# Gate and up weights of an expert side by side in each row of the weight buffer

### What does this kernel compute?

```python
def _hier_moe(xn, wg, bg, we, be, w1, w3, w2):
    ...
    h = jax.nn.silu(jnp.einsum('td,edf->tef', xt, w1)) * jnp.einsum('td,edf->tef', xt, w3)
    h = h * gates[:, :, None].astype(h.dtype)
    y = jnp.einsum('tef,efd->td', h, w2)
    return y.reshape(B, L, D).astype(xn.dtype)
```

### Which lines change?

A slot kept w1 and w3 of an expert one after the other in each partition: 8 rows of 256 elements of w1, then 8 rows of w3. Now it keeps, for each of the 8 rows k, the 256 elements of w1 and then the 256 of w3. The matmul of `up` reads the same 512 elements for each k, now contiguous, where they were two runs of 256. The loads of w1 and w3 read the same DRAM bytes, 8 KB in one run for each partition, and write them as eight runs of 1 KB, 2 KB apart, where they wrote one run of 8 KB. Sizes, order, waits and the number of instructions stay.

```diff
-        W13 = [s[:, 0:4096].rearrange("p (w k f) -> p w k f", w=2, k=KD) for s in (SLOT0, SLOT1, WCF, GYF)]
+        W13 = [s[:, 0:4096].rearrange("p (k f) -> p k f", k=KD) for s in (SLOT0, SLOT1, WCF, GYF)]
...
-        W13_KEPT = XNF[:, 0:4096].rearrange("p (w k f) -> p w k f", w=2, k=KD)
+        W13_KEPT = XNF[:, 0:4096].rearrange("p (k f) -> p k f", k=KD)
...
                 for half, w in enumerate((exp_w1, exp_w3)):
-                    sp.dma_start(w13[:, half, :, :],
+                    sp.dma_start(w13[:, :, half * FE:(half + 1) * FE],
                                  w[0, e].rearrange("(p k) f -> p k f", k=KD)).then_inc(s_w13[slot], 16)
...
-                        ins = pe.matmul(PS[2 + p][at:at + CAP, :], XGT[p][:, k, at:at + CAP], weights[two][0][:, :, k, :],
+                        ins = pe.matmul(PS[2 + p][at:at + CAP, :], XGT[p][:, k, at:at + CAP], weights[two][0][:, k, :],
                                         start=(k == 0), stop=(k == KD - 1), tile_position=(0, at), skip_group_check=True)
```

### What does the profiler show before the change?

The page is one execution under the profiler, slowest core; times in us unless marked ns, Lnnn a source line. Parts: engine busy times, 40 slices in busy tenths (PEclk is TensorE's granted clock), DMA queues, the critical chain, the costliest instruction groups (busy, mean ns, idle before and its releaser), DMA issues. The chain is left out here.

```text
span 626.8 us, 6560 instructions
## 1 busy us (share of the span) xinstructions
PE 510.4 (81%) x2320; PEld 297.0 (47%) x2320; DVE 229.6 (37%) x519; ACT 142.7 (23%) x267; POOL 80.3 (13%) x129
## 2 busy tenths in 40 slices
PE   2999999999999997999944995969595959599700
PEld 2788888546888873354533332323232323133200
DVE  1274112196679657523372111111111202011167
ACT  6220124640343645221010010100000000001233
POOL 4100000010022111100002011111111020201114
PEclk9999999999999997999965997979798978889955
DMA  8603030313035152910085899999999999968363
GB/s 275 195 2 135 0 135 0 135 37 136 0 112 204 46 165 96 382 59 33 33 339 212 346 419 422 420 420 415 422 400 420 415 419 406 420 260 363 118 275 136
DMA packets 33150, 144.62 MB, mean 231 GB/s; under 512 B 6489, under 2 KB 6661, under 8 KB 20320
## 3 DMA queue, kind: packets, MB, share of 16 engines
q1 hardware_dynamic: 22264, 100.57, 40.7%
q10 hardware_dynamic: 3888, 28.31, 11.0%
q0 software_dynamic: 6976, 15.44, 7.4%
HBM read 137.49 MB, written 15.10 MB: 243 GB/s over the span
## 5 line engine op out<-in xcount | busy, mean ns | idle before, releaser
L1390 PE MATMUL ps<-XNT,WC 128*128 128x260 f32 x640 | 145.0, 386 | 1.2 <-PE ps L1390 0.6
L1390 PEld LDWEIGHTS ps<-XNT,WC 128*128 128x128 f32 x640 | 121.9, 192 | 23.4 <-issue 4.0
L1629 PE MATMUL ps<-WC,XRC 128*64 128x512 f32 x128 | 65.0, 666 | 0.8 <-DMA GY<-in_exp_w 0.8
L1629 PE MATMUL ps<-GY,XRC 128*64 128x512 f32 x128 | 65.0, 667 | 0.0
L1617 PE MATMUL ps<-IDENT,T 128*128 128x128 f32 x128 | 24.3, 351 | 48.1 <-DMA T<-xn_rows,GIDX 46.8
L1551 PE MATMUL ps<-WC,GY 128*128 128x512 f32 x128 | 58.8, 612 | 0.9 <-DVE GY L1184 0.4
L1629 PE MATMUL ps<-SLOT,XRC 128*64 128x512 f32 x240 | 58.0, 607 | 0.4 <-DMA SLOT<-in_exp_w 0.4
L1294 DVE TENSOR_TENSOR XRC<-ps,XRC 128x256 f32<-128x256 f32 x16 | 6.8, 424 | 111.0 <-ACT XRC L810 111.0
L810 ACT ACTIVATE XRC<-ps 128x256 f32<-128x256 f32 x16 | 6.1, 383 | 175.4 <-PE ps L1629 175.4
L1289 DVE TENSOR_TENSOR XRC<-ps,G 128x512 f32<-128x512 f32 x32 | 20.6, 686 | 65.0 <-PE ps L1617 65.0
L1617 PEld LDWEIGHTS ps<-IDENT,T 128*128 128x128 f32 x128 | 20.4, 206 | 49.9 <-issue 48.0
(11 more groups left out here) (273 smaller groups left out, 593.2 us busy)
## 6 DMA issues: line engine op xcount, KB each, us to landing
SLOT<-in_exp_w SPq DMA_DIRECT2D x32, 1024.0 KB, 17.6
WC<-in_exp_w SPq DMA_DIRECT2D x18, 1024.0 KB, 8.0
GY<-in_exp_w SPq DMA_DIRECT2D x16, 1024.0 KB, 16.3
WC<-in_exp_w ACTq DMA_DIRECT2D x14, 1024.0 KB, 10.3
SLOT<-in_exp_w ACTq DMA_DIRECT2D x13, 1024.0 KB, 10.0
WC<-in_w_in SPq DMA_DIRECT2D x6, 2048.0 KB, 9.0
WC<-in_w_out SPq DMA_DIRECT2D x2, 2048.0 KB, 8.0
X<-in_x_prompt SPq DMA_DIRECT2D x4, 512.0 KB, 5.6
```

Source lines behind the costliest of these rows:

```text
L1390: ins = pe.matmul(ps[:, 0:HALF], WC[:, j % 2, k, m * P:(m + 1) * P], XNT[:, k, hf * HALF:(hf + 1) * HALF], start=(k == 0), stop=(k == KD - 1))
L1629: ins = pe.matmul(PS[2 + p][at:at + CAP, :], XGT[p][:, k, at:at + CAP], weights[two][0][:, :, k, :], start=(k == 0), stop=(k == KD - 1), t ...
```

### How fast was the old version?

| | before |
| --- | --- |
| median of 3 runs | 626.99 us (625.54 to 628.63) |
| profiled execution: time, span | 628.63 us, 626.8 us |
| TensorE (PE) busy | 510.4 us, 81% of the span |
| VectorE (DVE) busy | 229.6 us, 37% |
| ScalarE (ACT) busy | 142.7 us, 23% |
| GpSimd (POOL) busy | 80.3 us, 13% |
| DMA | 144.62 MB in 33150 packets, mean 231 GB/s |
| packets under 512 B, under 2 KB, under 8 KB | 6489, 6661, 20320 |

### Faster or slower?

New time over old: 1.0533, so slower.

| | before | changed |
| --- | --- | --- |
| median time | 627.55 us (625.54 to 628.63, 4 runs) | 661.67 us (661.12 to 662.04, 4 runs) |
| ratio, 95% interval | | 1.0533 (1.0500 to 1.0565) |
| span of the profiled execution | 626.8 us | 656.5 us |
| DMA packets | 33150 | 90494 |
| mean granted TensorE clock | 0.907 | 0.880 |

What follows compares the result with a forecast made beforehand. The prediction took DMA transfers to bound the expert loop. TensorE gains nothing; 1 KB packets add at most about 32 us, of which it took some two thirds, 21 us, giving 648 us, range 627 to 673.

Steps and rivals of the forecast that it cites:

- What bounds the loop: In the expert loop transfers set the pace: DMA engines busy throughout at 421 and 422 GB/s, TensorE 13.31 and 12.75 of 20 us.
- TensorE gains nothing: In the up-projection matmul, one run of 512 columns instead of two of 256 brings nothing; two runs already take 592 ns.
- Packets of 1 KB, and their price: Gate and up weight loads go in 1 KB packets instead of 8 KB, 47 ns each, at 347 GB/s instead of 421.
- upper bound of 32 us: Weight loads in the saturated stretch, about 60 of 64, cost at most about 32 us more at 347 GB/s.
- The discount: On the weight loads' added time, some two thirds of at most about 32 us was taken: 21 us.
- the 2 KB stretch: Input weights' loads with 2 KB runs, 386 GB/s with engines just as busy; the nearest row for pricing 1 KB packets.
- Writes cut at no cost, and smaller turns for the gathers: In the weight loads, 8 KB reads stay, cut writes cost nothing, gathers pass sooner: 626 us; chance of within 0.5% 0.25.

### Why the direction was right and the size came from a discount too many

**The main cause.** The expert loop lasts as long as the DMA engines need to bring in the weights, and the change cuts each 8 KB run of w1 and w3 into runs of 1 KB. Where nothing else is in flight, these loads move 348 GB/s with the engines full; the 8 KB runs of the loop, with the gathers' 4 KB among them, had moved 421. The 64 loads of 1.05 MB, 67.1 MB, take 193 us at the one rate and 159 us at the other, 34 us more. Eight of them are asked for before the loop, by 320 us; the 56 others move 58.7 MB, 169 us against 139, so that the rate explains about 29 us of the 34.1 measured (the two profiled spans are 29.7 us apart). With only the DRAM side of the loads cut into 1 KB runs, and SBUF layout and matmul as before, the kernel took 660.43 us and the same ratio, 1.0533. With only the matmul changed to one contiguous run it took 626.49 us, ratio 1.0001. In these two kernels the weight rows are not paired as the reference asks; the sizes and waits are those of before.

**What bounds the loop: right.** The prediction had the transfers set the pace. The engines were full before (share 1.02) and stay full (1.06 to 1.07 over 20 us), while TensorE is as busy as before, 510 us, in a longer span.

**TensorE gains nothing: right.** Its matmul with w1 and w3 takes 592 ns at the median with two runs of 256 and with one of 512, and the run with that edit alone shows no time off.

**Packets of 1 KB, and their price: right at full size.** From 85 ns for 2 KB and 311 ns for 8 KB the prediction worked out 47 ns and 347 GB/s; the trace has 48 ns and 348 GB/s. Its upper bound of 32 us, for 60 of the 64 loads, was within 2.1 us of the measured 34.1. It counted four loads too many for the full stretch; with 56 the same sum gives 30 us, so that the bound came this near partly by luck.

**The discount: wrong.** The prediction then took two thirds of its own sum, 21 us, on the grounds that the 2 KB stretch it had read held a ramp and strided reads of DRAM, so that a part of the price was not the packet's. That is the term that was mis-sized, 21 us where 34.1 was measured, and it put the forecast at 648 us for 661.67. With w1 and w3 themselves in runs of 2 KB, full stretches moved 387 and 388 GB/s, against the 386 of the stretch it distrusted; and reads cut in DRAM cost just what writes cut in SBUF cost. The stretch had been a fair sample.

**Writes cut at no cost, and smaller turns for the gathers: the first did not happen, the second did and bought nothing.** The prediction's strongest rival had the engines still read 8 KB at a time and the gathers come through sooner. The packets are of 1 KB. The median from issue to landing of a gather fell from 13.1 to 8.2 us and TensorE's wait for it from 46.8 to 12.7 us. It went with the size of the packets of w1 and w3: 10.1 us beside 4 KB and 8.7 beside 2 KB, but 15.2 us with runs of 512 B, which are recorded as packets of 8 KB again. The wait for w1 and w3 rose by more, from 0.8 to 66.7 us on one slot and from 0.4 to 2.4 on others. The three waits sum to 48.0 us before and 81.8 after, 33.8 more, near the time lost; it is rough bookkeeping, since the profiled spans differ by 29.7 us only. That what the gathers gained was paid by the weights is read from these sums; no run shows it alone.

**The fixed part of the price.** Eight packets of 1 KB at 48 ns take 384 ns where one of 8 KB takes 309, 24% more. The Trainium skill, page "DMA: Bandwidth & Descriptors", section "Why small descriptors are slow (HBM only)", states a fixed overhead of about 3 cycles for each packet beside one cycle for 32 bytes. An estimate from that page is 8 x 35 cycles for 259, 8% more for 8 KB. The traces agree with the form, a fixed part for each piece, and the measurement decides on the size. The same page of the Trainium skill, section "Specifications", puts the least transfer for line rate at 512 B; here w1 and w3 in runs of 512 B moved 285 GB/s with the engines full, and the kernel took 60.1 us more.

**What is open.** Some 5 us of the 34.1 are not explained by the rate of w1 and w3. How much the order of landing adds is not known: with 2 KB runs some 7 of the 19.6 us were stretches in which the engines had too little to do, with 1 KB runs the windows of 4 us with the engines under 0.95 busy, from 356 to 580 us, add up to about 2 us. No run took that part away alone.

### What carries over to other kernels?

Where the DMA engines are full, a layout is chosen first by how long a run each transfer keeps contiguous on both sides: 8 KB runs moved 421 GB/s (with some 4 KB among them), 2 KB 387, 1 KB 348 and 512 B 285. A matmul that streams two runs of 256 float32 elements took what one run of 512 takes, so making its operand contiguous earns nothing that could pay for shorter transfers. A price worked out from rows should be used whole, unless another row shows which part of it does not belong.

### What did the runs show of the hardware that was not expected?

Runs of 512 B are recorded as packets of 8 KB, so the count of packets can't tell them from whole ones: 33150 in the kernel before and in the one with 512 B runs, with 60.1 us between them. Their record is longer, 439 ns for 309 at the median.

Asking for a load can itself become slow. Issues of w1 and w3 in SyncE's queue, min/median/max in ns, of the kernel before and of the changed one:

```profile
L439 SPq DMA_DIRECT2D SLOT<-in_exp_w x30: 332/369/596, 250.3 to 538.6; - x30
```

```profile
L439 SPq DMA_DIRECT2D SLOT<-in_exp_w x30: 546/3272/9558, 246.6 to 565.7; - x30
```

With eight times the runs in each load the median issue takes 3.3 us instead of 0.37, and the longest 9.6 us. The engines' share stayed at 1.06 to 1.07 meanwhile, so no cost of its own is seen here. SyncE computes nothing; no run has such loads on an engine that also computes.
